# Odd sums of the depthwise convolution begun on TensorE with taps seven and nine, even sums on ScalarE

## What was changed

Taps 7 and 9 of the first seven pairs now begin the odd sums on TensorE, as two float32 matmuls for each of the two channel tiles, called amid the third tile of the pair (row tile 4). ScalarE makes the four diagonal matrices ahead and begins only the even sums. VectorE starts with five even taps alone, then takes odd and even ones in turn, then the last three odd ones alone, with a drain after each alone or each two; it has 22 taps instead of 23 on both tiles. The last pair's own scheme stays, with its semaphore counts shifted.

```diff
@@ -2949,6 +2949,8 @@
     LAST = 3
     DIAGONAL = range(BESIDE + 1, BESIDE + 9, 2)
     diagonal = lambda b, n: st.spare[:, 7 + b, n * P:(n + 1) * P]
+    BEGIN, AHEAD = (BESIDE + 1, BESIDE + 3), 5
+    begin_diagonal = lambda b, n: (st.spare[:, 9, (1 + n) * P:(2 + n) * P], st.spare[:, 2, (1 + n) * P:(2 + n) * P])[b]
     ADDED = {0: 0, 1: 1, 3: 0, 5: 1}
     dw0 = st.col0["dw0"]
     weights = st.params[:, dw0:dw0 + 16 * CONV_K].rearrange("p (k c) -> p k c", c=16)
@@ -2966,10 +2968,14 @@
     def silu(e, acc, i, p):
         return e.activation(st.A[:, ds(i * 4 + (16 + 2 * (p // 3)), 2), :], acc, ACT.Silu)
 
-    def act_products(e, i, p, posted, begins=2):
+    def act_products(e, i, p, posted, looped=True):
+        if looped:
+            for b in range(2):
+                for n, k in enumerate(BEGIN):
+                    e.activation(begin_diagonal(b, n), st.ident, ACT.Copy,
+                                 scale=weights[:, k, ds(i * 4 + (2 * (p // 3) + b), 1)]).then_inc(diagonals_in, 1)
         e.wait_ge(half_in, i * 2 + (p // 3 + 1))
-        for n in range(begins):
-            for b in range(2):
+        for n, b in ((0, 0), (0, 1)):
                 if n == 0 and b == 1:
                     e.wait_ge(*posted)
                 k = BESIDE + n
@@ -3016,15 +3022,28 @@
 
     def conv(e, i, p):
         h = p // 3
-        for k in range(BESIDE + 2, CONV_K):
+        even, odd = ([k for k in range(BESIDE + 2, CONV_K) if k % 2 == n and k not in BEGIN]
+                     for n in range(2))
+        pairs = [k for pair in zip(odd, even[AHEAD:]) for k in pair]
+        for at, k in enumerate(even[:AHEAD] + pairs + odd[len(even) - AHEAD:]):
             for b in range(2):
-                if k < BESIDE + 4:
-                    e.wait_ge(begun, i * 8 + (4 * h + 2 * (k - BESIDE - 2) + b + 1))
+                if at == 0:
+                    e.wait_ge(begun, i * 4 + (2 * h + b + 1))
+                if k == odd[0]:
+                    e.wait_ge(tapped, i * 4 + (2 * h + b + 1))
                 s = sums[:, 2 * (k % 2) + b, :]
                 e.scalar_tensor_tensor(s, U[:, b, k:k + S], wts[:, k, b:b + 1], s, ALU.mult, ALU.add)
-            if k % 2:
+            if k % 2 == 0 or at >= AHEAD + len(pairs):
                 e.drain()
         finish(e, i, h)
+
+    def tensor_begin(pe, posted, i, h):
+        pe.wait_ge(diagonals_in, i * 8 + (4 * h + 4))
+        pe.wait_ge(*posted)
+        for b in range(2):
+            for n, k in enumerate(BEGIN):
+                mm = pe.matmul(sums[:, 2 + b, :], begin_diagonal(b, n), U[:, b, k:k + S], start=(n == 0), stop=(n == 1))
+            mm.then_inc(tapped, 1)
 
     def finish(e, i, h):
         e.drain()
@@ -3044,7 +3063,7 @@
         return of
 
     def products_last(e, i, p):
-        act_products(e, LAST, p, (last.posted, last.posted_at(i, p)), 2 if p < 3 else 1)
+        act_products(e, LAST, p, (last.posted, last.posted_at(i, p)), p < 3)
         if p < 3:
             for b in range(2):
                 for n, k in enumerate(DIAGONAL):
@@ -3061,9 +3080,9 @@
         for at, k in enumerate(ahead + rest):
             for b in range(2):
                 if at == 0:
-                    e.wait_ge(begun, LAST * 8 + (4 + b + 1))
+                    e.wait_ge(begun, LAST * 4 + (2 + b + 1))
                 if at == len(ahead):
-                    e.wait_ge(tapped, b + 1)
+                    e.wait_ge(tapped, LAST * 4 + 2 + b + 1)
                 s = sums[:, 2 * (k % 2) + b, :]
                 e.scalar_tensor_tensor(s, U[:, b, k:k + S], wts[:, k, b:b + 1], s, ALU.mult, ALU.add)
             if at < len(ahead) or k % 2 == 0:
@@ -3072,7 +3091,7 @@
 
     def tensor_taps(pe):
         pe.wait_ge(last.posted, last.posted_at(0, 4))
-        pe.wait_ge(diagonals_in, 2 * len(DIAGONAL))
+        pe.wait_ge(diagonals_in, LAST * 8 + 4 + 2 * len(DIAGONAL))
         for b in range(2):
             for n, k in enumerate(DIAGONAL):
                 mm = pe.matmul(sums[:, 2 + b, :], diagonal(b, n), U[:, b, k:k + S],
@@ -3089,7 +3108,11 @@
     clearing = Part(ctx)
     clearing.vector(clear)
     clearing.gpsimd(lambda e: e.nop().then_inc(gate_free, 1))
-    last.within = lambda pe, i, p, k: tensor_taps(pe) if (p, k) == (5, 6) else None
+    seg.within = lambda pe, i, p, k: (tensor_begin(pe, (seg.posted, seg.posted_at(i, p - 1)), i, p // 3)
+                                      if (p % 3, k) == (2, 4) else None)
+    last.within = lambda pe, i, p, k: (tensor_taps(pe) if (p, k) == (5, 6) else
+                                       tensor_begin(pe, (last.posted, last.posted_at(0, 1)), LAST, 0)
+                                       if (p, k) == (2, 4) else None)
     last.chunk_ready = lambda c: (summed, c + 1)
     last.all_posted = lambda: (last.posted, last.posted_at(0, 4))
     return clearing, seg, last
```

## The computation

```python
proj = h @ w_in
a, b, z = jnp.split(proj, 3, axis=-1)
u = a * jax.nn.sigmoid(b)
c = lax.conv_general_dilated(u, dw_w[:, None, :], window_strides=(1,),
        padding=((CONV_WIDTH - 1, 0),), dimension_numbers=("NWC", "WIO", "NWC"),
        feature_group_count=D_INNER) + dw_b      # CONV_WIDTH = 31
...                                              # layer norm of c over channels
y = jax.nn.silu(cn).astype(h.dtype) * jax.nn.silu(z)
return y @ w_out
```

## Baseline

| what | value |
|---|---|
| time, median of 3 runs | 2593.75 us (2593.53 to 2593.91) |
| profiled execution | 2593.49 us, span 2590.4 us |
| TensorE matmul busy, whole span | 2514.1 us, 97% |
| VectorE busy, whole span | 1361.2 us, 53% |
| ScalarE busy, whole span | 668.8 us, 26% |
| GpSimd busy, whole span | 1562.8 us, 60% |
| VectorE's taps of the first seven pairs (L3024) | 322 operations, 220.3 us busy |
| chain that ended last, from 700 to 1110 us | TensorE's L1491 44.8%, VectorE's L3024 16.9% |

### Its profile

The page is one execution under the profiler, slowest core; times in us unless marked ns, Lnnn a source line. Parts: engine busy times, 40 slices in busy tenths (PEclk is TensorE's granted clock), DMA queues, the critical chain, the costliest instruction groups (busy, mean ns, idle before and its releaser), DMA issues.

```text
span 2590.4 us, 30886 instructions
## 1 busy us (share of the span) xinstructions
PE 2514.1 (97%) x11112; PEld 1991.4 (77%) x11112; DVE 1361.2 (53%) x1915; ACT 668.8 (26%) x1102; POOL 1562.8 (60%) x1061
## 2 busy tenths in 40 slices
PE   7999999999999999999999998999999999999998
PEld 6885588888877776788867886767888777888885
DVE  5996652221379999968214426244356144534345
ACT  3006721100254434421022114133114121300002
POOL 2640257766779898567633765524764467666653
PEclk8999999999999999999999999999999999999999
DMA  9640123333222322133321222311332223223321
GB/s 298 222 157 1 33 67 96 97 98 98 98 82 82 97 81 66 54 98 98 97 81 33 97 84 67 95 50 52 100 93 66 66 81 95 69 96 97 97 80 55
DMA packets 224138, 231.42 MB, mean 89 GB/s; under 512 B 12219, under 2 KB 213788, under 8 KB 223900
## 3 DMA queue, kind: packets, MB, share of 16 engines
q1 hardware_dynamic: 221104, 229.33, 28.0%
q10 hardware_dynamic: 2924, 0.66, 0.1%
HBM read 227.87 MB, written 2.10 MB: 89 GB/s over the span
## 4 chain that ended last, share of the span: by engine, by line
PE 78%; DVE 11%; DVEq 5%; ACT 2%; issue 1%; POOLq 1%; DMA 1%; ACTq 0%; POOL 0%; SPq 0%
PE PS L1491 60%; PE PS L1438 5%; DVE PS L3024 3%; PE PS L1299 3%; DVE A L489 2%; PE PS L2084 1%; DVEq L491 1%; DVEq L3026 1%; PE PS L958 1%; PE PS L2286 1%; PE PS L2303 1%; DVE PS L3068 1%; PE PS L2075 1%; PE PS L2671 1%; DVE X L1066 1%
## 5 line engine op out<-in xcount | busy, mean ns | idle before, releaser
L1412 POOL TENSOR_TENSOR Wl<-raw,Wh 128x512 fp32r<-128x512 f32 (+1 forms) x764 | 1035.3, 1386 | 28.8 <-issue 4.8
L1406 POOL TENSOR_SCALAR Wh<-raw 128x2048 fp32r<-128x2048 f32 (+2 forms) x195 | 366.4, 1880 | 825.3 <-issue 359.0
L1491 PE MATMUL PS<-Hh,Wh 128*128 128x512 f32 x1936 | 765.2, 395 | 33.1 <-POOL Wl L1412 18.1
L1491 PE MATMUL PS<-Hl,Wh 128*128 128x512 f32 x1936 | 759.2, 392 | 0.0
L1491 PE MATMUL PS<-Hh,Wl 128*128 128x512 f32 x1936 | 758.8, 392 | 0.0
L1491 PEld LDWEIGHTS PS<-Hh,Wh 128*128 128x128 f32 x1936 | 366.5, 189 | 120.4 <-POOL Wl L1412 16.1
L1491 PEld LDWEIGHTS PS<-Hh,Wl 128*128 128x128 f32 x1936 | 366.6, 189 | 77.8
L1491 PEld LDWEIGHTS PS<-Hl,Wh 128*128 128x128 f32 x1936 | 366.7, 189 | 77.0 <-issue 1.7
L1491 PE MATMUL PS<-Bh,Wh 128*128 128x512 f32 x688 | 269.3, 391 | 2.6 <-DVE Bl L3320 2.1
L1491 PE MATMUL PS<-Bl,Wh 128*128 128x512 f32 x688 | 267.7, 389 | 0.0
L1491 PE MATMUL PS<-Bh,Wl 128*128 128x512 f32 x688 | 267.7, 389 | 0.0
(11 more groups left out here) (497 smaller groups left out, 3009.1 us busy)
## 6 DMA issues: line engine op xcount, KB each, us to landing
raw<-in_w_in SPq DMA_DIRECT2D x44, 1024.0 KB, 5.6
raw<-in_w_ff SPq DMA_DIRECT2D x32, 1024.0 KB, 5.5
raw<-in_conv_w_in SPq DMA_DIRECT2D x24, 1024.0 KB, 5.2
raw<-in_ret_w_in SPq DMA_DIRECT2D x24, 1024.0 KB, 5.1
spare<-in_ada_w SPq DMA_DIRECT2D x20, 1024.0 KB, 7.7
raw<-in_w_up SPq DMA_DIRECT2D x20, 1024.0 KB, 5.4
raw<-in_w_out SPq DMA_DIRECT2D x8, 1024.0 KB, 5.2
raw<-in_conv_w_out SPq DMA_DIRECT2D x8, 1024.0 KB, 5.1
```

The costliest lines, as they stand in the source:

```text
L1406: pool.tensor_scalar(st.Wh[0:rows, slot, k, 0:cols], st.raw_slot(slot)[0:rows, k, 0:cols], 1.0, 1.0, ALU.mult, ALU.mult)
L1412: ins = pool.tensor_tensor(st.Wl[0:rows, slot, k, 0:cols], st.raw_slot(slot)[0:rows, k, 0:cols], st.Wh[0:rows, slot, k, 0:cols].bitcast(F3 ...
L1491: mm = pe.matmul(out, lhs, rhs, start=(k == parts[0][0] and n == 0), stop=(k == parts[-1][0] and n == 2))
```

## A guess before measuring

The prediction took VectorE's pace, with TensorE close behind, to bound the convolution stage. Saving 4.5 us less 2.5 to 3.5 us in the last round left a gain of 1 to 2 us: 2592.3 us, range 2588.5 to 2596.5.

## On the chip

New time over old: 1.0038, so close to no change.

The kernel after the change took 2602.63 us (median of 7 runs, 2601.07 to 2606.32) against 2593.75 us before (7 runs). The ratio is 1.0038, 95% interval 1.0029 to 1.0048. The prediction was 2592.3 us in a range of 2588.5 to 2596.5, so the time lies outside it, on the slower side.

The account below looks back on a forecast made before the run.

Parts of the forecast that it names:

- VectorE's pace of 37 us a pair: Convolution stage, about 258 us: VectorE's 46 taps of 32.30 us, then gating and closing sums, set the pace.
- TensorE close behind: Convolution stage: TensorE needs 33 us a pair and waits for GpSimd's split seven times, 18.1 us in all.
- something whose loop would get shorter: GpSimd's loop: ScalarE drops two first operations (1.29 us) ahead of products for which GpSimd waits 2.46 us.
- VectorE's saving: VectorE's taps in seven pairs: 32.3 becomes about 31.6 us, 0.7 us less a pair, near 4.5 us in all.
- In the first pairs that hides in the stalls.: First pairs: the 3.5 us a pair of added full-precision matmuls fits into TensorE's stalls.
- The last round: Pair six's third tile to the last diagonal taps: TensorE's 41.28 us without a stall grows by 3.5 us.
- an earlier split: Last round: an earlier split gives perhaps 1 us back of the 3.5 us growth.
- net gain of 1 to 2 us: Whole kernel: 4.5 us saved less 2.5 to 3.5 us lost in the last round.
- The rival that was named: Taps come after VectorE's five even ones, each pair waits about 1 us, TensorE binds throughout: 2597 us; no chance of its own.
- The chance of 0.08 for slower: Whole kernel: chance 0.08 given to a time slower by over 0.2%, against 0.81 for within 0.2%.

## Afterwards

### Why the prediction was wrong

The times of pairs and of the stage below are from one profiled execution of each kernel. The stage reaches from VectorE's first gating of the convolution module to the start of its last sum, and has eight pairs.

**The main cause.** Four float32 matmuls a pair were put into the third of the three weight tiles that TensorE works through for a pair. GpSimd splits each tile's weights ahead into one of two buffers, called slots, and the slot that the third tile reads is the one that GpSimd needs next. With the matmuls left out, so that two taps are computed nowhere, and everything else of the change kept, the kernel took 2592.46 us in place of 2602.63, so they cost 10.2 us; in the profiles the stage was 11.9 us shorter (287.38 for 299.24). With every matmul kept and one of GpSimd's five product sums moved so that it stands beside that tile, the kernel took 2595.93 us, 6.7 us less, though the same move costs the kernel before 4.2 us. So most of the loss is a matter of what stands beside the tile, and not of TensorE's load alone.

**What bounds the stage.** The prediction named VectorE's pace of 37 us a pair, TensorE close behind. That held for the kernel before, where VectorE waited at most 0.9 us at a time in this stage. It took GpSimd only as something whose loop would get shorter. This step failed: it left out that two weight slots tie TensorE and GpSimd into a ring. The third tile took 14.6 us with the taps, GpSimd's work beside it 12.0 us, and the 22 us of GpSimd work behind it can't start before the tile ends. GpSimd waited 2.9 to 4.4 us for it in each of six pairs, and the ring came to 37 us, so the pairs kept their old interval or a longer one, and the 0.8 us that VectorE saved were lost. The Trainium skill says, in "Perfetto Trace Analysis", section "Optimization Strategy", that the same gap repeating for a stretch, on the engine that should be saturated, can mean that there is not enough room on the chip for the next tile. The trace agrees in part: the gap repeats in six pairs and ends when TensorE gives back one of two slots, but it stands on GpSimd, the partner, while TensorE waited only 7.1 us for GpSimd in 220 us. A third slot was not tried.

**VectorE's saving.** The forecast was 31.6 us of taps for 32.3, and near 4.5 us over seven pairs (seven times its 0.7 are 4.9). The taps took 31.5 us, so this step was right in size. As a gain of the stage it was overstated: with no taps on TensorE the stage was 3.1 us shorter than before, because the pair before the last became 1.0 us longer (38.51 for 37.50 us). There VectorE waits 2.70 us for GpSimd's sum, which stands behind a split that waits for TensorE's tile; about 1.5 us of TensorE's delay there was a slower clock (granted clock 0.57 from 960 to 964 us after a wait of 3.14 us; in the kernel before, at the same place from 967 to 971 us, it was 1.00).

**"In the first pairs that hides in the stalls."** The prediction took the added matmuls to fit into TensorE's waits in all pairs but the last ones. This step failed. Against the same kernel without the matmuls, the second pair lost 4.0 us (39.84 for 35.88) and the four pairs in the middle 3.1 us together (148.25 for 145.17). TensorE had room by the sum: at full clock 144 matmuls of a pair took 32.6 of 36.9 us, which leaves 4.3 us for 3.44 us of added matmuls (the prediction had 33 and 3.5 us, which is 36.5 and not its 36.3). Of the 24 us of matmuls in all about half did hide. But each stall of TensorE stood at one place, ahead of the third tile, waiting for GpSimd; work inside the tile pushes GpSimd and brings the stall back. With the product sum moved, the four middle pairs took 145.20 us, as without the matmuls. There they are free, so the plain load of TensorE doesn't explain the loss in those pairs.

In the second pair the clock adds to it. After a wait of 3.68 us TensorE's granted clock from 784 to 788 us was 0.65, and the third tile took 16.1 us (7.14, 3.44 and 5.49). Beside GpSimd's 12.0 us that is 4.1 us too long, and the pair lost 4.0. Some 1.4 us of it are the slower clock, since the same 24 matmuls took 5.7 us in later pairs. In both other runs, without the matmuls and with the sum moved, the granted clock of these microseconds was 1.00.

**The last round,** the last two pairs. The forecast was a growth of 3.5 us, of which an earlier split would give 1 back, and a net gain of 1 to 2 us. That TensorE's stretch grows by the added matmuls was right, and the size too small: the pair before the last took 43.37 us, 4.9 us more than without the matmuls and 5.9 us more than before. The split came later and not earlier, and VectorE waited 7.5 us for the sums behind it. Of the 5.9 us, 3.5 us are that pair's own taps, for the kernel without them in that pair alone took 39.90 us there (2600.53 us as a whole, 2.1 us less). The rest is TensorE's lead, lost in the pairs before. Before, TensorE began the pair's third tile 2.0 us ahead of VectorE's gating; after, the tile begins 0.3 us behind it, and from there TensorE runs without a stall to the last diagonal taps. Moving the sum helps less there: the last two pairs together took 73.45 us in place of 75.24, and 70.40 us without the matmuls. Against the run without the matmuls that run still lost 5.8 us of stage, in the first pair (2.3), in the second (0.4), in the pair before the last (0.8) and in the last pair, waiting for its taps (2.2).

**The rival that was named** had two parts: VectorE would wait a microsecond a pair for taps that come late, and TensorE would bind throughout (2597 us). The first wasn't what happened: VectorE waited for the new taps 2.4 us in all, in one pair. The second was half of it: from the third tile of the second pair to the last pair's taps on TensorE, the chain of work that ended last runs through TensorE and GpSimd in turn, and not through VectorE. The chance of 0.08 for slower was low for a kernel in which a pair took 36.9 us of VectorE, 34.1 us of GpSimd and 32.6 us of TensorE before 3.4 us more were put on TensorE.

**What stays open.** Outside the stage the profiled executions differ by up to 3.7 us from one another, so the 1.3 us gain in time and the 3.1 us in the stage of the run without matmuls can't be told apart further. Taps in another tile of the pair weren't tried. Why the moved sum costs the first pair 2.3 us and the last pair 2.2 us was not tested.

### What to carry to other kernels

When work is added to an engine that has idle time, ask where in the loop that idle time stands and which buffer the lengthened stretch holds. Idle time ahead of a tile is no room for work inside the tile if the partner that fills the next buffer waits for the tile's end. Compare the stretch with the partner's work beside it. Here 14.6 against 12.0 us lengthened the ring; with the partner's sum moved beside the tile (14.6 us) the same addition was free in the middle pairs, and moving that work won 6.7 us where removing the added work won 10.2. Look at the last round by itself: here TensorE had no stall left behind it, and the 3.4 us of matmuls there cost 3.5 us.

### What the runs showed of the hardware

A float32 matmul of 128x128 by 512 columns appears as two matmul records (56 for 28 in the kernel after) and takes 0.86 us of TensorE (3.44 us for four), where a rounded one takes 0.227 us (the starts of 119 in a row, from 794.49 to 821.26 us, lie 26.77 us apart): 3.8 times as much. The Trainium skill, "FP8 and Floating Point Precision", section "TensorE Precision Notes", puts true FP32 at four passes through the array. The trace agrees with its 3.8 times.

TensorE ran at a lower clock at the start of some stretches that came after waits. In the kernel before, in pairs one and two (counted from zero), 144 matmuls in a row took 32.6 us from the first start to the last, after waits of 2.2 and 1.7 us; in pairs three to five they took 34.2 us, after waits of 3.3, 2.7 and 2.2 us. The granted clock shows it: 0.58 from 856 to 860 us, 0.65 from 893 to 897 us and 0.72 from 930 to 934 us, each right after such a wait, so part of each stretch was at 1.2 GHz; but 1.00 from 967 to 971 us after a wait of 2.3 us. The mean granted clock from 785 to 965 us was 0.97 of 2.4 GHz. Without waits, in the run with the sum moved and the taps kept, it was 1.00. So some 1.6 us in three of the pairs were a slower clock and not work, and went away when the engine was kept busy, which can be part of why half of the added matmul time could hide. What makes the clock fall after one wait and not after another of the same length, these runs don't show.
